# Repeated rows of v left out in the columns 4 to 31 in place of 5 to 29

## What was changed

`SHARED` (the first column behind those compared) goes from 30 to 32 and `PLAIN` (the first one compared) from 5 to 4, so 28 columns take part in place of 25. Their sums are numbered from the first one and lie five to a bank in the banks 2 to 7. The u product and the weight parts of column e + 3 follow the comparison of column e in place of e + 2. The last column, 31, is still fetched whole, in four quarters.

```diff
-SHARED = EXPERTS - 2
-PLAIN = 5
+SHARED = EXPERTS
+PLAIN = 4
...
         def sum_ap(e):
 
-            return bank[2 + e // 5][:, (e % 5) * PARTS * OWN:(e % 5 + 1) * PARTS * OWN]
+            n = e - PLAIN
+            return bank[2 + n // 5][:, (n % 5) * PARTS * OWN:(n % 5 + 1) * PARTS * OWN]
...
                     mm = pe.matmul(sum_ap(later), equal[e % EQUALS][:, (later - e) * P:(later - e + 1) * P], share_ap(e),
-                                   start=(e == PLAIN and later % 5 == 0), stop=True, skip_group_check=True)
+                                   start=(e == PLAIN and (later - PLAIN) % 5 == 0), stop=True, skip_group_check=True)
...
             push(PLAIN)
             add_rows(3)
             push(PLAIN + 1)
-            add_rows(4)
             push(PLAIN + 2)
             for e in range(PLAIN, EXPERTS - 1):
...
-            for e in range(4, PLAIN + 1):
+            for e in range(PLAIN, PLAIN + 2):
                 weigh(e)
             keep_ids(1)
-            weigh(PLAIN + 1)
+            weigh(PLAIN + 2)
             for e in range(PLAIN, SHARED):
                 count_equal(e)
-                weigh(e + 2)
+                if e + 3 < EXPERTS:
+                    weigh(e + 3)
...
             u_dot(5)
-            pick_own(4)
             u_dot(6)
             for e in range(PLAIN, SHARED):
                 compare(e)
-                u_dot(e + 2)
+                if e + 3 < EXPERTS:
+                    u_dot(e + 3)
                 share_out(e)
                 row_or_none(e)
                 if e >= PLAIN + 4:
                     pick_sum(e - 4)
             for e in range(SHARED - 4, SHARED):
                 pick_sum(e)
-            for e in range(SHARED, EXPERTS):
-                pick_own(e)
```

## The program it belongs to

```python
def peer_ffn(h, w_q, sub_keys, u, v):
    ...
    best_s, best_pos = lax.top_k(cand.reshape(B, S, PEER_HEADS, -1), PEER_TOPK)
    experts = jnp.take_along_axis(cand_idx.reshape(B, S, PEER_HEADS, -1), best_pos, axis=-1)
    gate = jax.nn.softmax(best_s, axis=-1)
    ...
        ue = u[eb]
        act = jax.nn.gelu(jnp.einsum('btd,bthkd->bthk', hb, ue).astype(jnp.float32), approximate=False)
        return jnp.einsum('bthk,bthkd->btd', (gb * act).astype(h.dtype), v[eb])
```

## The kernel as it stood

| | before |
|---|---|
| time, median of 3 runs | 799.45 us (791.21 to 812.84) |
| profiled execution, span of the slowest core | 779.5 us |
| PE busy | 589.1 us (76%) |
| DVE busy | 362.8 us (47%) |
| ACT busy | 254.0 us (33%) |
| POOL busy | 97.9 us (13%) |
| read from HBM | 260.25 MB, 334 GB/s over the span |
| `push` on PE (L787) | 325 matmuls, 28.7 us |
| counts on ACT (L1129) | 25, 39.6 us |
| u products on DVE (L1660) | 32, 73.1 us |

### One profiled run, no edit

The page is one execution under the profiler, slowest core; times in us unless marked ns, Lnnn a source line. Parts: engine busy times, 40 slices in busy tenths (PEclk is TensorE's granted clock), DMA queues, the critical chain, the costliest instruction groups (busy, mean ns, idle before and its releaser), DMA issues.

```text
span 779.5 us, 11276 instructions; the slowest of 8 cores (775.9 to 779.5 us)
## 1 busy us (share of the span) xinstructions
PE 589.1 (76%) x4732; PEld 378.2 (49%) x4732; DVE 362.8 (47%) x645; ACT 254.0 (33%) x444; POOL 97.9 (13%) x84
## 2 busy tenths in 40 slices
PE   4799999998999999999888655666662565544355
PEld 3687878865668887877763200002221243221112
DVE  4835481535547564754441100001158788655641
ACT  4523231341425634322332000000212598644420
POOL 1200000000000000000000000000044377433230
PEclk9899999999999999999997765555666657655555
DMA  8999999999999999999999999999999999999994
GB/s 265 341 343 338 327 347 337 343 332 331 346 342 345 318 341 340 343 330 329 337 343 343 324 345 340 345 338 335 341 339 339 338 330 342 335 335 335 337 343 153
DMA packets 36689, 258.32 MB, mean 331 GB/s; under 512 B 4563, under 2 KB 4567, under 8 KB 5763
## 3 DMA queue, kind: packets, MB, share of 16 engines
q1 hardware_dynamic: 26784, 191.77, 72.7%
q0 software_dynamic: 9664, 65.30, 24.7%
q10 hardware_dynamic: 192, 0.55, 0.3%
HBM read 260.25 MB, written 0.26 MB: 334 GB/s over the span
## 4 chain that ended last, share of the span: by engine, by line
DMA 48%; PE 38%; DVE 7%; ACT 4%; issue 3%; POOL 1%; SPq 0%; DVEq 0%; POOLq 0%
PE bank L376 21%; DMA ring_sb<-peer_v,v_rows_sb 11%; PE bank L417 7%; DMA ring_sb<-w_wo 7%; DMA ring_sb<-w_v 6%; DMA ring_sb<-w_x 5%; DMA ring_sb<-w_wqb 4%; DMA ring_sb<-w_bn 3%; DMA ring_sb<-w_wqa 3%; DMA ring_sb<-w_bs 3%; PE bank L393 3%; DMA ring_sb<-w_wink 2%; DMA ring_sb<-peer_v,expert_sb 2%; DVE ring_sb L1660 2%; ACT w_hi_sb L903 1%
## 5 line engine op out<-in xcount | busy, mean ns | idle before, releaser
L1209 DVE TENSOR_TENSOR ring_lo_sb<-ring_sb,w_hi_sb 128x2048 fp32r<-128x2048 f32 x44 | 100.8, 2291 | 171.4 <-ACT w_hi_sb L903 171.1
L903 ACT ACTIVATE w_hi_sb<-ring_sb 128x2048 fp32r<-128x2048 f32 x44 | 84.1, 1912 | 195.1 <-DMA ring_sb<-w_x 83.2
L799 PE MATMUL bank<-ring_sb,g_row_sb 128*32 128x256 f32 x496 | 55.2, 590 | 91.1 <-DMA ring_sb<-peer_v,v_rows_sb 62.2
L417 PE MATMUL bank<-ring_sb,late_sb 128*32 128x512 f32 (+1 forms) x512 | 81.1, 759 | 48.8 <-DMA ring_sb<-w_bs 16.9
L376 PEld LDWEIGHTS bank<-h_hi_sb,w_hi_sb 128*128 128x128 f32 x576 | 71.2, 191 | 36.3 <-issue 31.4
L376 PE MATMUL bank<-h_hi_sb,w_hi_sb 128*128 128x256 f32 x576 | 78.4, 289 | 8.1 <-ACT w_hi_sb L903 7.4
L1660 DVE CUSTOM_DVE_ANT_0 ring_sb<-ring_sb,kT_sb 128x2048 f32<-128x2048 f32 x32 | 73.1, 2286 | 9.7 <-DMA ring_sb<-peer_u,expert_sb 9.5
L376 PE MATMUL bank<-h_lo_sb,w_hi_sb 128*128 128x256 f32 x576 | 75.1, 284 | 0.0
L376 PE MATMUL bank<-h_hi_sb,ring_lo_sb 128*128 128x256 f32 x576 | 75.0, 283 | 0.0
L799 PEld LDWEIGHTS bank<-ring_sb,g_row_sb 128*32 128x32 f32 x496 | 17.6, 149 | 114.0 <-DMA ring_sb<-peer_v,v_rows_sb 70.3
L376 PEld LDWEIGHTS bank<-h_lo_sb,w_hi_sb 128*128 128x128 f32 x576 | 71.8, 193 | 0.0
(11 more groups left out here) (285 smaller groups left out, 633.1 us busy)
## 6 DMA issues: line engine op xcount, KB each, us to landing
ring_sb<-w_mg SPq DMA_DIRECT2D x32, 1024.0 KB, 16.8
ring_sb<-w_q SPq DMA_DIRECT2D x16, 1024.0 KB, 13.6
ring_sb<-w_z SPq DMA_DIRECT2D x16, 1024.0 KB, 19.0
ring_sb<-w_x SPq DMA_DIRECT2D x16, 1024.0 KB, 17.0
ring_sb<-w_bn SPq DMA_DIRECT2D x16, 1024.0 KB, 22.2
ring_sb<-w_bs SPq DMA_DIRECT2D x16, 1024.0 KB, 26.3
ring_sb<-w_wo SPq DMA_DIRECT2D x16, 1024.0 KB, 26.0
ring_sb<-w_v SPq DMA_DIRECT2D x8, 1024.0 KB, 22.6
```

Source lines behind the costliest of these rows:

```text
L417: mm = pe.matmul(b[j * OWN:(j + 1) * OWN, 0:cols], lhs(kt), w[:, at:at + cols], start=(kt == 0), stop=(kt == KT - 1 and kind not in bias_r ...
L799: mm = pe.matmul(bank[h][j * OWN:(j + 1) * OWN, 0:S].rearrange("p (q c) -> p q c", q=2), pick_ap(e), by_block[:, h, j], start=False, stop= ...
L903: return act.activation(out, x, ACT.Copy)
L1209: v.tensor_tensor(lo_ap(n), slot_ap(n), hi_of(m).bitcast(F32), ALU.subtract).then_inc(lo_ready, 1)
```

## A guess before measuring

From about 600 us on the prediction took the kernel to be bound by its DMA transfers, so the change is worth the bytes dropped: 799.45 - 2.2 + 0.3 = 797.5 us, with a range of 789 to 806 us.

## On the chip

The edit hardly moved the run time (-0.39%).

| | before | after |
|---|---|---|
| time, median of 22 runs each, in turns | 792.58 us | 790.42 us |
| ratio after to before, 95% interval | | 0.9961 (0.9944 to 0.9978) |
| profiled execution, span of the slowest core | 779.5 us | 788.5 us |
| bytes on the gathers' queue, mean of 8 cores | 65.46 MB | 64.83 MB |

The changed kernel is 0.39% faster, 3.1 us of 792.58 us (1.7 to 4.4 us). In some executions of every kernel the cores of a die, or two of them, are granted a lower clock and take longer; the ratios leave out the longest of these, and where the rest of them would mislead, a median of the executions without them ("undisturbed", no core's mean granted clock under 0.79) stands beside the ratio. The three runs of before that were known ahead of the prediction have a median of 799.45 us, the 22 runs one of 792.58 us.

A forecast was written before the change was run, and what follows sets the result against it.

The forecast's parts named there:

- the base: Whole kernel: the time before the change, taken as 799.45 us, from which the other terms were counted.
- Bytes left out: Gathers of v: 28 columns compared in place of 25 drop some 90 rows more, 0.73 MB, 2.2 us at 338 GB/s.
- What is added: Start of the gathers: longer counts add 0.3 us; column 4's gather goes out about 1 us later, some five in flight.
- The way to the other side: ScalarE, 620 to 640 us: it becomes the limit, the queue runs dry for 5 us, the kernel ends at 802 us.
- The u products: Tiles of v: held one round longer, but the u product moves with them, so nine tiles stay queued.
- The tail: End of the kernel: as before, the last gather goes out with about 16 us of transfers ahead of it.

The follow-up runs named there:

- the second comparison: The changed kernel, unedited, run again in turns with the kernel before: 784.13 us, 0.9998 of before (0.9970 to 1.0027).
- first trace: The first profiled execution of the unchanged kernel before: span of the slowest core 779.5 us.

## Review

### Why the prediction was off, and what of its mechanism held

**What made the time.** The one thing in the change that saves time is the 0.63 MB less of v that a core moves (65.46 to 64.83 MB, 77 rows of 8 KB) in a stretch that transfers limit. With all rows of v fetched and every comparison, count and sum kept, the kernel took 1.0098 of the time of before, where the changed kernel beside it took 0.9998: 7.9 us for 3.38 MB, or 2.3 us for a MB. The 0.63 MB are then worth 1.5 us (0.9 to 2.0 us). Set against it is a gap in the transfers that the change makes where its first gather with rows left out is issued; it is told below. What is left is small: the ratio to before was 0.9961 (0.9944 to 0.9978) in one comparison and 0.9998 (0.9970 to 1.0027) in another, together about 2.3 us faster with 1.2 us of doubt to either side. Why the first comparison shows 3.1 us, more than the bytes are worth, was not settled.

The traces don't show a gain at all. From the gather of column 3 of v to the end of the core, averaged over the undisturbed cores, it took 165.0 us in both traces of the kernel before, 166.8 and 165.3 us in the two of the changed kernel, and 173.0 us with all rows fetched. The two of the changed kernel lie 1.5 us apart, so single executions can't settle a net effect of this size; they do show the price of the bytes.

**The failed step: the base.** The prediction's sum was the time before, less 2.2 us for bytes, plus 0.3 us for added work. Its first term, 799.45 us, was the median of three runs that lay 21 us apart; 22 runs have a median of 792.58 us. That one term puts the forecast of 797.5 us 5 us above even the unchanged kernel, and 7 us above the measured 790.42 us. With the right base the same sum gives 790.7 us. That this lies so near 790.42 us is in part luck, as the other two terms were off too and the 3.1 us of the first comparison did not come again in the second (0.2 us).

**Bytes left out.** The prediction reckoned, from the square of the number of columns compared, that some 90 more rows, 0.73 MB, would be dropped, worth 2.2 us at the full rate of the transfers. It was 77 rows, 0.63 MB, and 1.5 us by the measured price. The mechanism held: the DMA engines are 0.98 or more busy from 660 to 760 us in the changed kernel, and bytes put back cost time.

**What is added.** The prediction put the added work at 0.3 us, a term for which no row gives a size, and the later issue of column 4's gather at 1 us, covered by some five gathers in flight. This step failed as well. Column 4 is the first column that the change adds to those compared. Its gather of v goes out 2.0 to 2.4 us later than before, counted from the gather of column 3, since it now waits for a count that waits for the comparison and the ids. Ahead of the first comparison TensorE spreads the ids by four matmuls; on cores where its granted clock is at its lower level while it does so, another 1.8 us come on top, in either kernel. And not five gathers were in flight there but three, with 7.2 us of transfers left (core 2 of the kernel before, at 622.4 us). The prediction had read "some five" from a wait of 15.5 us that begins only at 641 us, when the queue had filled again. So the transfers have a gap: in the trace beside the second comparison they are 0.71 to 0.98 busy from 620 to 640 us on the eight cores of the changed kernel, mean 0.85, where the six undisturbed cores of before show 0.94 to 1.00. That leaves 3.0 us a core without transfers on average and 5.8 us on the worst, which is also the slowest core of that execution. In the trace beside the first comparison the shares were 0.89 to 0.98.

With column 4 gathered whole and so without that wait, its gather was back at 8.7 us behind column 3's (8.8 us before the change). On the cores where the ids are spread at the higher clock the shares were 0.95 to 0.99 in place of 0.76 to 0.98, on those at the lower clock 0.81 and 0.92 in place of 0.71 to 0.82. So that wait makes a large part of the gap; what it costs in time was within the noise (0.9982, 0.9952 to 1.0012). What is left of the gap may go with the longer rounds (the work on one column), in which ScalarE is 18.1 to 19.2 of 20 us busy; no run took these away by themselves.

**The way to the other side.** The prediction named one: ScalarE becomes the limit, the queue runs dry for 5 us and the kernel ends at 802 us, slower than before. The queue did run dry, for up to 5.8 us, and the chain of waits runs through ScalarE's weights and counts until 677 us, where it had become one of transfers at 641 us before. The loss of time that it gave to this did not come: net of the bytes the kernel is no slower.

**The u products.** The prediction said that the u product moves with the tiles of v, so that nine tiles stay queued. By itself the third column ahead shows no gain: with it alone the kernel before took 0.9997 (0.9972 to 1.0022) of its time. But it is what makes the earlier first column bearable. With the changed columns and the u products two columns ahead the kernel took 1.0078 (1.0045 to 1.0110), 3.6 us more than before in undisturbed executions, and all cores were without transfers for 5 to 7 us of the 20 between 620 and 640 us. The product of u6 is then behind the comparison that waits for the ids, and frees its tile 5.5 us late.

**The tail.** The prediction had it as before, with 16 us of transfers ahead of the last gather. The row it read is the gather of column 30, the last whole one; four quarter gathers of column 31 follow it until 772 us. In the changed kernel column 30 waits for a count too: its gather went out at 767.1 us and landed 13.2 us later, where it had 15.8 us before, 21.4 us ahead of the end in place of 24.9 us. The reserve is smaller, but no gap shows on that core: its DMA share is 0.97 or more in every 4 us from 760 to 776 us.

### What to carry to other kernels

Where transfers limit a stretch, a saved byte is worth its transfer only as long as the queue of issues never runs dry. So look for the first issue that the saving makes wait, and count how much is queued at that very moment, and on each core, not on the mean. The slowest core is timed, and here a core that issued a gather 2 us later at a thin spot, on top of a lower clock, was up to 5.8 us without transfers, more than 0.63 MB could bring back. An engine's product that frees a buffer belongs ahead of work that waits for something else: in this kernel one product of 2.3 us behind such a wait made it some 4 us slower than before. And when three times of a kernel lie 21 us apart, forecast the ratio and give the absolute time a base with its own doubt.

### What the runs showed of the hardware

A gathered row whose index is out of bounds is not moved, but stays as a packet of under 512 bytes: the packets on the queue are 9664 in all kernels here, while the bytes go from 64.66 to 68.21 MB. It gave back 19 ns of the 24 ns that 8 KB take at 337 GB/s, a difference within the doubt of the two ratios.

Whole gathers of 1.05 MB that were issued into a gap of the transfers landed 5.6 us (all rows fetched, core 4) and 6.0 us (u products two ahead, core 2) after their issue, where 1.05 MB at 337 GB/s take 3.1 us. By this estimate the issue has to come some 2.5 to 3 us ahead of the moment at which the queue would be empty.

The highest window of 20 us in these traces has 352 GB/s. Behind 660 us, with the DMA engines 0.98 or more busy, the windows of 20 us have 317 to 346 GB/s. The Trainium skill, page "DMA: Bandwidth & Descriptors", section "Specifications", gives a limit of about 358 GB/s from HBM for a core; the traces agree, the highest window being 2% under it.

How late the first limited gather goes out also hangs on TensorE's granted clock. The four matmuls of 128x512 that spread the ids take 1.98 us on some cores and 3.78 us on others of one execution. Windows laid on the slow ones (core 0 of the changed kernel, trace of the second comparison, 620.2 to 624.0 us) and on the quick ones (core 2 of the kernel before, first trace, 615.9 to 617.9 us) have the granted clock at its two levels, 0.50 (1.2 GHz) and 1.00 (2.4 GHz):

```profile
620.20:624.00 3.80, 3.80 (x8) 1.26 (x12) 0.00 (x0) 1.01 (x3) 1.46 (x2) 0.50 0.57 153
```

```profile
615.90:617.90 2.00, 1.97 (x8) 0.74 (x12) 0.00 (x0) 1.06 (x2) 1.69 (x2) 1.00 0.98 324
```

In both cases the first four such matmuls, some 5 us earlier, ran 3.78 us at the lower level. So TensorE, though it is not the limit in this stretch (11.39 of 20 us busy on core 0), helped to set how dry the queue of transfers ran on the slowest core.
